# A gather phase of 130 unrolled slots, with weighted sums in quarters and adaLN products in column groups

### Which function is being tuned?

```python
D_MODEL, PEER_HEADS, PEER_NKEYS, PEER_DQ, PEER_TOPK = 1024, 8, 128, 256, 16

m = jax.nn.silu(c) @ w_ada + b_ada            # c: 1 prompt row and 8 sample rows; w_ada 1024 x 6144
sh1, sc1, g1, sh2, sc2, g2 = split6(m)
h = rms_norm(x, norm1_g) * (1 + sc1) + sh1
...                                           # attention, pooling, merge: x becomes x1
h2 = rms_norm(x, norm2_g) * (1 + sc2) + sh2
y = x + g2 * peer_ffn(h2, ...)

def peer_ffn(h, w_q, sub_keys, u_tab, v_tab):
    q = (hf @ w_q).reshape(T, PEER_HEADS, 2, PEER_DQ // 2)
    sc = jnp.einsum('thcd,hcnd->thcn', q, sub_keys)
    s_half, i_half = lax.top_k(sc, PEER_TOPK)
    cand = s_half[:, :, 0, :, None] + s_half[:, :, 1, None, :]      # 16 x 16 per head
    best, pos = lax.top_k(cand.reshape(T, PEER_HEADS, 256), PEER_TOPK)
    expert = ia * PEER_NKEYS + ib                                   # one of 16384
    gate = jax.nn.softmax(best, axis=-1)
    act = jax.nn.gelu(jnp.einsum('td,thkd->thk', hf, u_tab[expert]))
    return jnp.einsum('thk,thkd->td', gate * act, v_tab[expert])    # 128 rows of 1024 per token, from each table
```

### Which lines change?

- The expert part has 130 slots in one order, 128 of the prompt and the sample's two ahead of the last two; all are unrolled on every engine, without loops.
- The query products of heads 2 to 7, the routing parts, the transposes of a block turn, the softmax parts and the sample's work are put into slots by tables.
- Sums stand in banks 0 to 3, h2 and x1 in banks 4 to 7, and query products and scores in banks 6 and 7 alone. ScalarE empties the scores, VectorE did.
- A weighted sum multiplies 64x64 diagonals: 16 matmuls per slot in place of 8, on the four quarters of the array. Odd rows of a pair go to the other half of the partitions in their own two banks; ScalarE swaps these halves back at a block's end.
- A product of the adaLN projection gets its nine columns padded to 32; its eight blocks of weights go to four column groups in turn. The transpose that follows is a matmul with a matrix that adds the four groups.
- h2 in rows is no longer kept for the prompt in SBUF; VectorE reads it from PSUM in every slot.

```diff
-OVER = 4
-OVER_FROM = 3
-TURN = 4
+ADA_M = 32
+PRE = -1
+def late_units():
+    units = {PRE: [("pq", 0), ("pq", 1), ("sc", 0), ("pq", 2), ("sc", 1), ("h", 0), ("pq", 3), ("sc", 2)], 0: [("sc", 3)]}
+    for head in range(2, PH):
+        slot = 2 * (head - 2) if head < 5 else 4 * head - 12
+        for at_slot, unit in ((slot, ("pq", 2 * head)), (slot + 1, ("sc", 2 * head)), (slot + 1, ("pq", 2 * head + 1)), (slot + 2, ("sc", 2 * head + 1))):
+            units.setdefault(at_slot, []).append(unit)
+    units[19] = [("g2b", 0), ("g2b", 1)]
+    for b in range(NB):
+        units[PB * b + 3 if b else 20] = [("x1", b)]
+        if b < NB - 1:
+            units[PB * b + 5 if b else 22] = [("h", b + 1)]
...
+def route_parts():
+    for head in range(1, NB * PH):
+        for r in range(4):
+            slot = 2 * (head - 1) + r // 2 if head < 4 else 4 * head - 10 + r
...
+SLOTS_IN_ORDER = [("p", n) for n in range(NB * PB - 2)] + [("s", 0), ("s", 1)] + [("p", n) for n in (NB * PB - 2, NB * PB - 1)]
...
-    bank_of = [i % BANKS if i < sums_from else 2 + (i - sums_from) % (BANKS - 2) for i in range(len(plan))]
+    bank_of = [i % BANKS if i < sums_from else 6 + (i - sums_from) % 2 for i in range(len(plan))]
...
 @block.gpsimd
+        def gather(table, buf, used, landed, s):
+            kind, n = SLOTS_IN_ORDER[s]
+            if s >= 2:
+                pool.wait_ge(used, s - 1)
             for i in range(GS):
...
+        for s, (kind, n) in enumerate(SLOTS_IN_ORDER):
+            if kind == "s":
+                pool.wait_ge(sample_routed, 2)
+            elif n % 4 == 0:
+                pool.wait_ge(routed, n // 4 + 1)
+            gather(peer_u, u_rows, u_used, u_landed, s)
+            if s:
+                gather(peer_v, v_rows, v_used, v_landed, s - 1)
...
 @block.scalar
+        def swapped_halves(slots_done):
+            act.wait_ge(v_used, slots_done)
             for i in range(2):
+                h = slice(i * 512, (i + 1) * 512)
+                act.activation(swap_rows[0:HD, h], psum[HD:P, 2 + i, :], ACT.Copy)
+                act.activation(swap_rows[HD:P, h], psum[0:HD, 2 + i, :], ACT.Copy).then_inc(swap_ready, 1)
...
+                for i in range(GS):
+                    ins = act.activation(diags[:, side * GS + i, :], two_idents, ACT.Copy, scale=coefs[:, side, i:i + 1])
...
 @block.vector
+        for s, (kind, n) in enumerate(SLOTS_IN_ORDER):
...
+            dve.wait_ge(u_landed[side], landed(s))
             for i in range(GS):
...
+                ins = dve.tensor_tensor_reduce(row, row, h_psum(b) if kind == "p" else h_all[:, n * GS + i, :], 1.0, 0.0,
                                                ALU.mult, ALU.add, acts[:, side, i:i + 1])
             ins.then_inc(u_used, 1)
+            for g, part in ROUTE_PARTS.get(s, ()):
+                route_head(g, part)
...
+                if n and n % PB == 0:
+                    finish(b - 1)
...
 @block.tensor
         def ada_products(i):
-            end(product(begin(("ada_rows", i))[0:9, :], [(scT[:, k, :], w[:, k, :]) for k in range(8)]))
+            groups = P // ADA_M
+            for k in range(8):
+                j = k % groups
+                ins = pe.matmul(o[j * ADA_M:(j + 1) * ADA_M, :], scT[:, k, :], w[:, k, :], start=(k < groups), stop=(k >= 8 - groups))
...
-                ins = pe.transpose(o[:, n * 9:(n + 1) * 9], ada_rows[i][0:9, n * P:(n + 1) * P], ident[0:9, 0:9])
+                ins = pe.matmul(o[:, n * 9:(n + 1) * 9], ada_rows[i][:, n * P:(n + 1) * P], ada_fold, start=True, stop=True)
...
-            for i in range(GS):
-                for h in range(2):
-                    ins = pe.matmul(psum[:, 2 * (b % 2) + h, :], diags[:, side * GS + i, :],
-                                    v_rows[side * GS + i][:, h * 512:(h + 1) * 512],
-                                    start=False, stop=False, skip_group_check=True)
+            for pair in range(0, GS, 2):
+                for h in range(2):
+                    hs = slice(h * 512, (h + 1) * 512)
+                    for i, bank_i, swapped in ((pair, h, False), (pair + 1, 2 + h, True)):
+                        for src in (lower, upper):
+                            dst = (upper if src is lower else lower) if swapped else src
+                            row = side * GS + i
+                            ins = pe.matmul(psum[dst, bank_i, :], diags[src, row, :], v_rows[row][src, hs],
+                                            start=(first and pair == 0), stop=False, skip_group_check=True)
             ins.then_inc(v_used, 1)
...
+        for s in range(len(SLOTS_IN_ORDER)):
+            for what, i in LATE_UNITS.get(s, ()):
+                unit(what, i)
+            if s:
+                weighted_sums(s - 1)
```

More of the change, by code:

```diff
@@ L98, in constants @@
     return k
-def score_tiles(m):
-    return {0: (), 1: (0, 1), 2: ()}.get(m, (m - 1,))
+PRE = -1
[10 more added lines that the diff above has]
+            units[PB * b + 5 if b else 22] = [("h", b + 1)]
+    units[110] = [("sample_turn", 0)]
+    units[112] = [("sample_x", 0)]
+    units[113] = [("sample_x", 1)]
+    for t in range(S):
+        units[114 + t] = [("pick", t)]
+    return units
+def route_parts():
+    parts = {}
+    for head in range(1, NB * PH):
+        for r in range(4):
+            slot = 2 * (head - 1) + r // 2 if head < 4 else 4 * head - 10 + r
+            parts.setdefault(slot, []).append((head, r))
+    return parts
+PB = SLOTS // GS
+SLOTS_IN_ORDER = [("p", n) for n in range(NB * PB - 2)] + [("s", 0), ("s", 1)] + [("p", n) for n in (NB * PB - 2, NB * PB - 1)]
+LATE_UNITS = late_units()
+ROUTE_PARTS = route_parts()
+EXPS = {PRE: (0,), 1: (1,), 5: (2, 3), **{4 * g - 2: (g, g + 1) for g in range(4, NB * PH, 2)}}
+RECIPROCALS = {3: (1,), 7: (2, 3), **{4 * g - 1: (g, g + 1) for g in range(4, NB * PH, 2)}}
+SAMPLE_ROUTE = 104
 def bank_plan():
@@ L146, in bank_plan @@
     plan += ada_rows(8) + ada_rows(9) + ada(8) + ada(9) + ada_rows(10) + ada_rows(11) + ada(10) + ada(11)
[L147 to L153, removed]
+    plan += [(("h2s", i), "A") for i in both]
+    for slot in sorted(LATE_UNITS):
+        for what, m in LATE_UNITS[slot]:
+            if what == "pq":
+                plan += [(("pq", m, h), "A") for h in both]
+            elif what == "sc":
+                plan += [(("sc", m), "A"), (("scs", m), "A")]
+            elif what == "g2b":
+                plan += [(("g2b", m), "A")]
     return plan
@@ L232, in decoder_layer @@
     vecT = at(take(68), 68)
-    ones = at(take(P), P)
-    scT = at(take(C * 9), C * 9, C)
+    ones = at(take(1), 1)
+    scT = at(take(C * ADA_M), C * ADA_M, C)
+    ada_fold = at(take(9), 9)
     gqk = at(take(2 * HD), 2 * HD, 2)
@@ L270, in decoder_layer @@
     o_h = o_ring - C * TT
-    ada_places = [o_q + i * 512 for i in range(4)] + [o_h + 2048 + i * 512 for i in range(3)] + [o_q + i * 512 for i in range(5)]
+    ada_places = [o_q + i * 512 for i in range(4)] + [o_h + 2048 + i * 512 for i in range(3)] + [o_q + 2600 + i * 512 for i in range(5)]
     ada_rows = [at(o, 512) for o in ada_places]
@@ L284, in decoder_layer @@
     xs_rows, g2s_rows = at(o_sk + 4096 + S * D, D), at(o_sk + 4096 + (S + 1) * D, D)
-    h2n = at(take(5 * D), 5 * D, 5)
+    h2s = at(take(D), D)
+    swap_rows = at(take(D), D)
     o_g2b = take(D)
@@ L406, in _ @@
             sp.dma_start(hs_in[h * S:(h + 1) * S], sc[0:S, NB * 16 + 2 * h:NB * 16 + 2 * h + 2, :]).then_inc(sample_rows_loaded, 16)
[L407 to L411, removed]
+        for b in range(NB - 1):
+            sp.wait_ge(y_ready, 2 * (b + 1))
+            sp.dma_start(y_prompt[0, b * P:(b + 1) * P, :], y_rows).then_inc(y_stored, 16)
+        sp.wait_ge(sample_y_ready, 1)
+        sp.dma_start(y_sample[:, 0, :], xs_rows[0:S, :]).then_inc(y_stored, 16)
+        for i in range(2):
+            h = slice(i * 512, (i + 1) * 512)
+            sp.wait_ge(y_ready, 2 * (NB - 1) + i + 1)
+            sp.dma_start(y_prompt[0, (NB - 1) * P:T, h], y_rows[:, h]).then_inc(y_stored, 16)
+        sp.wait_ge(y_stored, 16 * (NB + 2))
     def slot_rounds(i):
@@ L464, in gather @@
                 pool.indirect_dma_start(
[L465 to L487, removed]
+                    out=buf[s % 2 * GS + i], out_offset=None, in_=table[0],
@@ L621, in _ @@
[L621 to L653, removed]
@@ L671, in _ @@
+        swapped_halves(len(SLOTS_IN_ORDER))
     @block.vector
     def _(dve):
-        steps = [0, None]
+        steps = [0]
         def link(ins):
-            if steps[1] is not None:
-                dve.drain()
-                return
             ins.then_inc(dve_step, 1)
@@ L944, in loop, with route_head @@
-        def loop(first, end, body):
-            with dve.Fori(first, end) as it:
-                steps[1] = it
-                body(it)
-            steps[1] = None
-        def step(b, it, k, routing, h=None):
-            n, side = it * TURN + (b * STEPS + k), k % 2
```

(175 more changed lines are left out.)

380 lines of the change are left out of this document (109 added, 271 removed).

### What did one profiled run look like?

The page is one execution under the profiler, slowest core; times in us unless marked ns, Lnnn a source line. Parts: engine busy times, 40 slices in busy tenths (PEclk is TensorE's granted clock), DMA queues, the critical chain, the costliest instruction groups (busy, mean ns, idle before and its releaser), DMA issues.

```text
span 2036.3 us, 16401 instructions
## 1 busy us (share of the span) xinstructions
PE 1662.0 (82%) x4939; PEld 867.1 (43%) x4939; DVE 1075.1 (53%) x2685; ACT 367.2 (18%) x987; POOL 1042.4 (51%) x1066
## 2 busy tenths in 40 slices
PE   6899999999989995777767666767777776778878
PEld 2358874876756662333323222323333332333332
DVE  4111421314257676897566666647676664444443
ACT  2011343001212121112111111211112111111111
POOL 2100000000164555777757777757777775767774
PEclk9899899999989998989889999998899998889999
DMA  9423114144289877999989999989999998999996
GB/s 295 80 90 107 42 52 124 42 145 153 60 332 334 305 277 285 398 410 410 377 336 409 410 410 410 409 322 381 410 410 410 410 385 306 410 394 410 410 410 265
DMA packets 196406, 612.40 MB, mean 301 GB/s; under 512 B 21808, under 2 KB 39508, under 8 KB 196218
## 3 DMA queue, kind: packets, MB, share of 16 engines
q0 software_dynamic: 155216, 551.61, 70.1%
q1 hardware_dynamic: 41130, 60.04, 9.2%
HBM read 607.78 MB, written 3.59 MB: 300 GB/s over the span
## 4 chain that ended last, share of the span: by engine, by line
PE 50%; DMA 18%; POOL 16%; issue 7%; DVE 7%; ACT 1%; DVEq 1%; SPq 0%; ACTq 0%; POOLq 0%
PE psum L1351 22%; PE psum L1104 20%; DMA arena<-in_peer_v,arena 16%; POOL arena L464 16%; PE psum L1166 4%; DVE arena L956 3%; DMA arena<-in_w_in 1%; ACT arena L498 1%; DMA arena<-in_x_sample 1%; PE psum L1439 1%; PE psum L1193 1%; PE psum L1335 1%; DVE arena L868 0%; PE psum L1428 0%; DVE arena L869 0%
## 5 line engine op out<-in xcount | busy, mean ns | idle before, releaser
L1351 PE MATMUL psum<-arena 128*128 128x512 f32 x2048 | 1002.7, 647 | 324.8 <-DMA arena<-in_peer_v,arena 265.3
L1351 PEld LDWEIGHTS psum<-arena 128*128 128x128 f32 x2048 | 411.7, 206 | 901.8 <-issue 701.3
L464 POOL DMA_INDIRECT arena<-in_peer_u,arena x512 | 501.0, 978 | 399.1 <-issue 149.0
L956 DVE CUSTOM_DVE_ANT_0 arena<-arena,psum 128x1024 f32<-128x1024 f32 x400 | 464.6, 1218 | 327.8 <-DMA arena<-in_peer_u,arena 262.0
L464 POOL DMA_INDIRECT arena<-in_peer_v,arena x512 | 497.1, 971 | 179.5 <-issue 142.4
L1104 PE MATMUL psum<-arena 128*128 128x260 f32 (+2 forms) x1812 | 447.4, 407 | 10.6 <-ACT arena L498 8.0
L1104 PEld LDWEIGHTS psum<-arena 128*128 128x128 f32 (+1 forms) x1812 | 319.8, 180 | 128.4 <-issue 78.7
L618 ACT ACTIVATE arena<-arena 128x128 f32<-128x128 f32 x512 | 163.5, 390 | 271.6 <-DVE arena L961 271.6
L614 ACT ACTIVATE arena<-arena 128x4 f32<-128x4 f32 x128 | 26.2, 205 | 770.6 <-DVE arena L956 770.6
L498 ACT ACTIVATE arena<-psum 128x512 f32<-128x512 f32 (+9 forms) x181 | 75.6, 451 | 452.0 <-PE psum L1104 310.3
L956 DVE CUSTOM_DVE_ANT_0 arena<-arena 128x1024 f32<-128x1024 f32 x112 | 130.5, 1220 | 37.0 <-DMA arena<-in_peer_u,arena 36.7
(11 more groups left out here) (200 smaller groups left out, 829.8 us busy)
## 6 DMA issues: line engine op xcount, KB each, us to landing
arena<-in_w_ada SPq DMA_DIRECT2D x12, 2048.0 KB, 8.5
arena<-in_w_in SPq DMA_DIRECT2D x6, 2048.0 KB, 19.1
arena<-in_peer_u,arena POOLq DMA_INDIRECT x520, 6.9
arena<-in_peer_v,arena POOLq DMA_INDIRECT x520, 7.0
arena<-in_peer_wq SPq DMA_DIRECT2D x16, 512.0 KB, 9.1
arena<-in_w_out SPq DMA_DIRECT2D x2, 2048.0 KB, 13.6
arena<-in_x_prompt SPq DMA_DIRECT2D x4, 512.0 KB
arena<-in_w_branch_attn SPq DMA_DIRECT2D x2, 1024.0 KB, 9.7
```

The source lines that it names most:

```text
L464: pool.indirect_dma_start(out=buf[side * GS + i], out_offset=None, in_=table[0], in_offset=bass.IndirectOffsetOnAxis(ap=eidx[:, b, slot:sl ...
L956: ins = dve.tensor_tensor_reduce(rows_i, rows_i, h2n[:, b, :] if h is None else h, 1.0, 0.0, ALU.mult, ALU.add, acts[:, side, i:i + 1])
L1351: ins = pe.matmul(psum[:, 2 * (b % 2) + h, :], diags[:, side * GS + i, :], v_rows[side * GS + i][:, h * 512:(h + 1) * 512], start=False, s ...
```

### How fast was the old version?

| | |
|---|---|
| median of 3 runs | 2040.57 us |
| profiled execution | 2038.34 us |
| its span | 2036.3 us |
| PE busy | 1662.0 us (82%) |
| VectorE busy | 1075.1 us (53%) |
| GpSimd busy | 1042.4 us (51%) |
| ScalarE busy | 367.2 us (18%) |
| DMA | 612.40 MB, mean 301 GB/s |

### Did it help?

New time over old: 0.9367, so faster.

| | before | after |
|---|---|---|
| median | 2039.53 us | 1911.2 us (1908.49 to 1913.64) |
| ratio after to before | | 0.9367, interval 0.9348 to 0.9386 |
| span of the profiled execution | 2036.3 us | 1911.8 us |
| PE busy | 1662.0 us | 1321.0 us |
| granted PE clock, mean | 0.94 | 0.82 |

A forecast was written before the change was run, and what follows sets the result against it. From about 565 us DMA was taken to bound the kernel, with PE full ahead of the gathers. 45 (ramp) + 40 (turns) + 15 (end) - 7 + 42 + 4 = 139 us saved, so 1,901 us, range 1,870 to 1,980.

The forecast's parts named there:

- The bound: From about 565 us to the end: DMA limits the kernel, 10.2 us per four-slot step, 1,330 us for 130 steps.
- The ramp: Early gather slots: side-by-side 64x64 quarters cut a sum from 7.1 to about 3.5 us; 45 us taken back.
- The way to a slower kernel: Weighted sums: quarters do not overlap, a step costs 14 to 16 us, kernel ends near 2,550 us; slower given 0.13.
- The smaller risk: Weighted sums: only two quarters overlap, costing some 25 us.
- The turns: Three block turns, about 15 us lost at each: letting them overlap takes back 40 us.
- The start: Ahead of the gathers, PE full: adaLN products give 42 us, dropped h2n transposes 4, one more query product costs 7.
- The adaLN term: Ahead of the gathers: column groups save about 4.7 us on eight to nine of twelve products, 42 us.
- The query product: Ahead of the gathers: the first routing waits for one more query product, minus 7 us.
- The transposes: Ahead of the gathers: dropping most h2n transposes gives 4 us.
- The end: Kernel's end, 20 us lost: sample steps moved ahead of the last two take back 15 us.
- Instruction fetch of unrolled code: Full queues: fetching the unrolled code was named a smaller risk of a slower kernel, with no size given.

### Why the prediction of 1,901 us held, and which of its terms did not

The forecast was 1,901 us (1,870 to 1,980), faster; measured were 1911.2 us, ratio 0.9367. The cause is that DMA, which carries 4.19 MB a slot at 410 GB/s or 10.2 us, starved less. It lost 67.2 us in the first 260 us of the gathers (the ramp) and loses 10.1; it lost 43.5 us around the three block turns and loses 11.5; and the gathers start 33.9 us sooner. Three parts of the change, each put back alone, cost 38 us (the quarter sums), 40 us (the adaLN products in column groups) and 18 us (the early transposes of h2): 96 of the 128 us gained.

That the forecast came within 10 us of the time is in part luck: it had 12 us too little for the ramp, against 8 too much at the turns, 5 at the start and 17 at the end.

- **The bound: right.** The engines' work decides only where DMA waits for it. PE has 341 us less to do and the time fell by 128. Away from the block turns DMA moves 409 GB/s where it moved 410, and a slot still takes 10.2 us.
- **The ramp, forecast 45 us: right in kind, 57.1 us measured.** The step was that four 64x64 quarters run side by side and bring an early slot to 12 us of PE. Measured were 3.67 us for a weighted sum in place of 7.13, and 12.7 us for a slot in place of 15.3. With full 128x128 sums put back alone the kernel took 1949.4 us, 38 more, and 46.2 us were lost in the ramp in place of 10.1; with only the query products packed again, 1919.4 us, 8 more. So the quarter sums, far more than the spreading, carry the ramp. With both put back the ramp lost 54.4 us, against 67.2 in the kernel before; the other 13 us were not isolated. The Trainium skill, TensorEngine Tiling (Array Packing), Key Properties, says that different tiles can do matmuls in parallel; the trace agrees, where a stretch of 0.43 us holds eight passes with neighbours on four quarters, and two while a single quarter works.
- **The way to a slower kernel: real, and it did not occur.** It was that the quarters do not overlap. With the same 32 passes issued four matmuls in a row on one quarter, a sum took 8.99 us and the kernel 2054.8 us (a single execution), more than before the change. The forecast price of 14 to 16 us a sum was that of no overlap at all, which no run showed. The smaller risk, an overlap of only two quarters, was priced at 25 us. No run held at two quarters throughout; full sums take about what two would (an estimate: 16 passes in turn at the 0.43 us between two of them make 6.9 us, and full sums took 7.0), and they cost 38 us.
- **The turns, forecast 40 us: 32 measured.** Before, VectorE waited 16.1 us for the transposes of h2, which PE did at the turn behind a weighted sum, and the next gather went out 11.3 us late. With these transposes put back behind the last sum of the block, VectorE waited 15.1 us, the gather 11.2, and the kernel took 1929.3 us, 18 more. 14 us of the turns' gain come from other moves and were not isolated. With full sums the turns run as fast as with quarters (390 GB/s).
- **The start, forecast 39 us (42 for the adaLN products, 4 for the transposes left out, 7 back for a query product ahead of the first routing): 33.9 us measured.** Five other kernels with nothing changed ahead of the first gather issued it at 514.8 to 521.3 us, where it was 519.17, so the gain is 32 to 38 us. The adaLN term of 42 us has the right size: with those products plain again the kernel took 1950.95 us, 40 more, and the first gather went out at 561.89 us in place of 519.17, 42.7 later. That is partly luck. The step was that eight to nine of twelve products give 4.7 us each, and the first ones nothing, since they wait for weights. A product takes 1.92 us in place of 7.0, but the first four and the earlier weights of `w_in` behind them gave 20.1 us, and the other eight only 24.6, about 3 each, of which a lower clock in the query products that follow took 1.9 back. The query product was sized right: from the first query product to the first gather it is 28.7 us before (524.34 to 553.04) and 37.7 us after (481.43 to 519.17), but 35.8 us (526.07 to 561.89), 7.1 more than before, where the adaLN products were plain again and the clock was 1.00. The transposes gave less than their 4 us: ahead of the first gather PE spent 4.59 us on them before and 2.96 us after.
- **The end, forecast 15 us back: wrong, 1.6 us lost.** This is the step that failed. I took it that sample slots ahead of the last two of the prompt would let DMA run to the end. It does not: the last prompt slots bring a tail of their own, as long as the sample's was. The last of PE and of GpSimd's gathers after the change:

```profile
1870.22 8.74 PE L1375 MATMUL psum<-arena 128*8 128x512 f32 x16 [4.41 <-DMA arena<-in_peer_v,arena]
1880.32 7.05 PE L1375 MATMUL psum<-arena 128*8 128x512 f32 x16 [1.35 <-DMA arena<-in_peer_v,arena]
...
1897.74 5.36 PE L1393 MATMUL psum<-arena 64*64 64x512 f32 x32 [1.99 <-DMA arena<-in_peer_v,arena]
```
```profile
1879.24 0.93 POOL L505 DMA_INDIRECT arena<-in_peer_v,arena  x1 [1.12 <-PE psum L1375]
...
1887.64 0.94 POOL L505 DMA_INDIRECT arena<-in_peer_v,arena  x1 [3.74 <-PE psum L1375]
```

  The last of PE before, the sum of both sample slots:

```profile
2018.21 13.89 PE L1439 MATMUL psum<-arena 128*8 128x512 f32 x32 [1.39 <-issue]
```

  After the change the last rows land at 1897.7 us, and 14.1 us follow without a gather: the last weighted sum of 5.36 us, and 8.7 us behind it (1903.1 to 1911.8) with four copies of 0.6 us that swap the halves back, six steps of 0.69 us on VectorE, and the store. Before, DMA fell silent at about 2023 us, and 13 us followed: the rest of the sample's sum and 5 us behind it (2031.3 to 2036.3). About 13 of the 19.5 us lost at the end after the change lie in this tail. The smaller part is a wait: a sample slot's sum is still 16 passes, 8.74 and 7.05 us, and the gathers of `peer_v` for the last two slots waited 1.12 and 3.74 us for these sums; DMA moved 252 GB/s from 1885 to 1890 us. This is read from the traces; no run changed the end.
- **Instruction fetch of unrolled code, named as a small risk: not seen.** The instruction queues moved 1.26 MB in place of 0.75 and held 0.2% of the DMA time.

### What carries over to other kernels?

Where a steady stage is bound by DMA, a faster TensorE pays only where DMA waits for it: count the DMA time lost stretch by stretch against the steady rate, and ask of each dip which engine held the next transfer. Small tiles of the array pay only if neighbouring matmuls of the program lie on different tiles; the same matmuls in another order took 8.99 us in place of 3.67. Operands of the next block (here h2 in PSUM) should be made well before the turn and not behind its last sum.

### What did the runs show of the hardware?

- At a granted clock of 1.00 four quarters of 64x64 do 32 float32 passes of 512 columns in 3.67 us; full 128x128 matmuls need 7.03 us for the 16 passes that do the same work. A quarter's pass lasts as long as a full one (median 589 against 592 ns), its weight load is shorter (133 against 189 ns).
- Four groups of 32 columns of the array do the 16 passes of an adaLN product in 1.92 us; one group of nine columns took 7.05 us for them.
- The freed PE was given a lower clock. In steady stretches of 250 us the granted clock is 0.98 with PE busy for 180.8 us, and 0.73 after with 141.16 us; the mean of the kernel fell from 0.94 to 0.82, and with full sums put back it was 0.92. The levels are 1.2 and 2.4 GHz, and a share of 0.73 is a mix of them. A weighted sum so takes 5.15 to 6.57 us in that stretch and not 3.67, still well under the 10.2 us of DMA. The Trainium skill, TensorE: Matmul & The Clock Gate, What's actually happening, says that a gate passes more or fewer clock pulses according to how busy PE has recently been; the two kernels agree in direction. The lower clock costs nothing in the steady stretch (409 GB/s against 410), but at the end the sums lie on the path that ends last: the first sample sum takes 8.74 us, the second, at a clock of 1.00, 7.05, and the last weighted sum 5.36 us in place of 3.67.
